# The opening of a hybrid decoder layer: six PSUM banks, finer waits, and two norm folds on GpSimd

**Profiler page.** One profiled execution on the slowest core, in us unless ns is written; L12 is line 12 of the kernel. 1 busy time (PEld: TensorE's weight loads), 2 busy tenths in 40 slices (PEclk: granted clock), 3 DMA queues, 4 the chain that ended last, 5 costly groups with the idle time before them and its releaser, 6 DMA issues.

```text
span 1890.5 us, 36316 instructions
## 1 busy us (share of the span) xinstructions
PE 1869.0 (99%) x14337; PEld 1826.6 (97%) x14337; DVE 1368.6 (72%) x2127; ACT 802.8 (42%) x1278; POOL 35.0 (2%) x27
## 2 busy tenths in 40 slices
PE   8999999999999999999999999999999999999997
PEld 8999999999999999998898899999999999999997
DVE  7876766766666885578888668986776667756784
ACT  6423232323445673146565646523232223354553
POOL 0000000000000000000101100000000000000000
PEclk9999999999999999999999999999999999999999
DMA  5253433344898783210100464243434433599775
GB/s 190 79 190 122 148 129 137 132 164 142 269 294 259 221 267 111 61 43 25 36 31 30 140 243 168 87 171 124 144 122 161 150 129 139 171 303 294 227 239 181
DMA packets 115308, 296.60 MB, mean 157 GB/s; under 512 B 13137, under 2 KB 44761, under 8 KB 110329
## 3 DMA queue, kind: packets, MB, share of 16 engines
q1 hardware_dynamic: 115048, 294.93, 45.8%
q10 hardware_dynamic: 144, 0.03, 0.0%
HBM read 221.25 MB, written 73.00 MB: 156 GB/s over the span
## 4 chain that ended last, share of the span: by engine, by line
PE 92%; DVE 4%; ACT 1%; issue 1%; DMA 1%; SPq 1%; DVEq 0%; ACTq 0%
PE PS L654 9%; PE PS L656 9%; PE PS L655 9%; PE PS L763 7%; PE PS L765 7%; PE PS L764 7%; PE PS L663 5%; PE PS L664 5%; PE PS L665 5%; PE PS L886 2%; PE PS L887 2%; PE PS L888 2%; PE PS L627 2%; PE PS L629 2%; PE PS L628 2%; PE PS L1077 2%
## 5 line engine op out<-in xcount | busy, mean ns | idle before, releaser
L763 PE MATMUL PS<-x_hi,w_hi 128*128 128x344 f32 x960 | 309.5, 322 | 3.7 <-DVE w_lo L2133 3.7
L765 PE MATMUL PS<-x_hi,w_lo 128*128 128x344 f32 x960 | 306.8, 320 | 0.0
L764 PE MATMUL PS<-x_lo,w_hi 128*128 128x344 f32 x960 | 306.4, 319 | 0.0
L1294 ACT ACTIVATE silu_g<-silu_g 128x344 f32<-128x344 f32 x92 | 45.0, 491 | 444.1 <-DVE silu_g L2113 259.2
L663 PE MATMUL PS<-x_hi,w_hi 128*128 128x344 f32 x640 | 204.6, 320 | 0.0
L664 PE MATMUL PS<-x_lo,w_hi 128*128 128x344 f32 x640 | 204.2, 319 | 0.0
L665 PE MATMUL PS<-x_hi,w_lo 128*128 128x344 f32 x640 | 203.7, 318 | 0.0
L2140 DVE TENSOR_TENSOR x_lo<-t_raw,x_hi 128x688 fp32r<-128x688 f32 x120 | 104.0, 867 | 114.1 <-ACT x_hi L1402 113.4
L763 PEld LDWEIGHTS PS<-x_hi,w_hi 128*128 128x128 f32 x960 | 180.3, 188 | 5.8 <-DVE w_lo L2133 4.8
L764 PEld LDWEIGHTS PS<-x_lo,w_hi 128*128 128x128 f32 x960 | 180.3, 188 | 0.8
L765 PEld LDWEIGHTS PS<-x_hi,w_lo 128*128 128x128 f32 x960 | 180.2, 188 | 0.0
(11 more groups left out here) (311 smaller groups left out, 4438.9 us busy)
## 6 DMA issues: line engine op xcount, KB each, us to landing
raw<-in_w_gu SPq DMA_DIRECT2D x88, 512.0 KB, 4.3
t_raw<-spill_h SPq DMA_DIRECT2D x238, 172.0 KB, 2.9
raw<-in_w_down SPq DMA_DIRECT2D x152, 256.0 KB, 3.6
d_raw<-in_w_down SPq DMA_DIRECT2D x44, 512.0 KB, 6.2
spill_s<-d_sum SPq DMA_DIRECT2D x22, 1024.0 KB, 5.2
raw<-spill_s SPq DMA_DIRECT2D x88, 256.0 KB, 4.5
spill_h<-T SPq DMA_DIRECT2D x22, 688.0 KB, 3.1
spill_h<-h_odd SPq DMA_DIRECT2D x22, 516.0 KB, 2.7
```

Of the source, the lines that this page charges most:

```text
L763: nc.tensor.matmul(PS[:, bank, :GW], hi[:, c], vh, start=opens, stop=False, skip_group_check=again)
L764: nc.tensor.matmul(PS[:, bank, :GW], hi[:, c], vl, start=False, stop=False, skip_group_check=again)
L765: mm = nc.tensor.matmul(PS[:, bank, :GW], lo[:, c], vh, start=False, stop=closes, skip_group_check=again)
```

**Old kernel.**

- median of 3 runs: 1889.91 us (1889.72 to 1893.48)
- the profiled execution: time, span: 1892.27 us, 1890.5 us
- TensorE busy: 1869.0 us (99%)
- VectorE busy: 1368.6 us (72%)
- ScalarE busy: 802.8 us (42%)
- GpSimd busy: 35.0 us (2%)
- granted TensorE clock, mean: 0.998
- TensorE busy in 8.40 to 13.00 us: 4.07 us
- TensorE busy in 13.00 to 20.00 us: 6.47 us
- TensorE busy in 20.00 to 28.00 us: 8.00 us
- TensorE busy in 28.00 to 32.00 us: 3.26 us

**Reference program.**

```python
D_MODEL, D_FF, EPS = 1024, 2816, 1e-6

def rms_norm(x, g):
    xf = x.astype(jnp.float32)
    r = xf * lax.rsqrt(jnp.mean(xf * xf, axis=-1, keepdims=True) + EPS)
    return (r * g.astype(jnp.float32)).astype(x.dtype)

def half_step_ffn(x, g_pre, g_post, w_gu, w_down):
    h = rms_norm(x, g_pre)
    gate, up = jnp.split(h @ w_gu, 2, axis=-1)
    y = (jax.nn.silu(gate) * up) @ w_down
    return x + 0.5 * rms_norm(y, g_post)
```

**Change tried.** The six units of the first weight pair each get a bank of their own (banks 0 to 5) in the first feed-forward block, so they wait for no evacuation; the three sums go to banks 6 and 7. The units of the second and third token group wait for each of the eight low tiles singly. GpSimd folds the squares of the first two groups, each down to one tile, in place of VectorE, and these two sums read one tile. Each sum stands one unit later in TensorE's order (the third behind the last unit), and ScalarE computes the first inverse after the third group's high parts.

```diff
+        sum_bank.update({("S", 0, g): 6 + g % 2 for g in range(NG)})
...
-        folded_twice = (("S", 0, 1), ("S", 0, 2), ("F", 0, 2), ...
+        folded_once = (("S", 0, 0), ("S", 0, 1))
+        folded_twice = (("S", 0, 2), ("F", 0, 2), ...
...
-                tiles = KT // 4 if n in folded_twice else KT // 2 if n in fold_no or n in y_fold_no else KT
+                tiles = 1 if n in folded_once else KT // 4 if n in folded_twice else KT // 2 if n in fold_no or n in y_fold_no else KT
...
-            def pair_unit(n, u, g, o, ready=lambda k: None, rank=lambda g: g):
+            def pair_unit(n, u, g, o, ready=lambda k: None, rank=lambda g: g, banks=3):
...
-                bank = (2 * r + o) % 3
-                pe.wait_ge(S["unit_evac"], u + 2 * r + o + 1)
+                bank = (2 * r + o) % banks
+                if banks == 3:
+                    pe.wait_ge(S["unit_evac"], u + 2 * r + o + 1)
...
-            def x0_ready(k):
-                if k < KT - 1:
-                    pe.wait_ge(S["x0_low"], k + 1)
-                else:
-                    pe.wait_ge(S["x_split_lo"], 1)
+            def tile_ready(g):
+                def ready(k):
+                    if k < KT - 1:
+                        pe.wait_ge(S["x0_low"], (KT - 1) * g + k + 1)
+                    else:
+                        pe.wait_ge(S["x_split_lo"], g + 1)
+                return ready
...
-            pair_unit(0, 0, 0, 0, x0_ready)
-            pair_unit(0, 0, 0, 1)
+            pair_unit(0, 0, 0, 0, tile_ready(0), banks=6)
+            pair_unit(0, 0, 0, 1, banks=6)
+            pair_unit(0, 0, 1, 0, tile_ready(1), banks=6)
             norm_sum(("S", 0, 0))
-            pe.wait_ge(S["x_split_lo"], 2)
-            pair_unit(0, 0, 1, 0)
-            pair_unit(0, 0, 1, 1)
+            pair_unit(0, 0, 1, 1, banks=6)
+            pair_unit(0, 0, 2, 0, tile_ready(2), banks=6)
             norm_sum(("S", 0, 1))
-            pe.wait_ge(S["x_split_lo"], 3)
-            pair_unit(0, 0, 2, 0)
+            pair_unit(0, 0, 2, 1, banks=6)
             norm_sum(("S", 0, 2))
-            pair_unit(0, 0, 2, 1)
             ffn(0, 0, 0, 0)
...
+            pool_seq = Seq(pool, S["pool_seq"])
+            def fold(n):
+                q = sq_bufs[sq_no[n]]
+                pool.wait_ge(S["sq_done"], norm_no[n] + 1)
+                for w in (KT // 2, KT // 4):
+                    pool_seq(nc.gpsimd.tensor_tensor(q[:, 0:w], q[:, 0:w], q[:, w:2 * w], ALU.add))
+                nc.gpsimd.tensor_tensor(q[:, 0:1], q[:, 0:1], q[:, 1:2], ALU.add).then_inc(S["y_folded" if n[0] == "F" else "sq_folded"], 1)
+            fold(("S", 0, 0))
+            fold(("S", 0, 1))
...
             gained_hi(-1, 1)
-            inverse(("S", 0, 0))
             x_square(1)
             act.wait_ge(resid_full[2], 16)
             gained_hi(-1, 2)
+            inverse(("S", 0, 0))
             x_square(2)
             inverse(("S", 0, 1))
             inverse(("S", 0, 2))
-            act.wait_ge(S["dve_seq"], 5)
+            act.wait_ge(S["dve_seq"], 4)
...
+                    if b == -1 and m < KT - 1:
+                        low.then_inc(S["x0_low"], 1)
...
+                def open_bank(v):
+                    return v % 6 if f == 0 and v < 6 else v % 3
...
             split_lo(1, 1)
-            fold(("S", 0, 0))
             gained_low(-1, 1)
+            gained_low(-1, 2)
 
             def rest_of_the_input():
-                fold(("S", 0, 1))
-                gained_low(-1, 2)
+                dve.wait_ge(S["sq_folded"], 2)
                 fold(("S", 0, 2))
```

More of the change, by code:

```diff
@@ L344, in build @@
  "pTs_done s_attc_done "
- "dve_seq cleared vecs_in w0_half x0_in x0_low y_gained y_half_scaled x_half_new x1_low "
+ "pool_seq dve_seq cleared vecs_in w0_half x0_in x0_low y_gained y_half_scaled x_half_new x1_low "
  "p_done p_read part_copied s_sum s_high s_low xn_done xs_done xs_high xs_low xp_high xp_low "
@@ L363, in build @@
             sum_bank.update({("F", b, 2): 6, ("F", b, 1): 4, ("F", b, 0): 6})
+        sum_bank.update({("S", 0, g): 6 + g % 2 for g in range(NG)})
         sum_bank.update({("S", 1, 2): 0, ("S", 1, 1): 1, ("S", 1, 0): 7})
         LAST_S1 = norm_no[("S", 1, 0)] + 1
-        folded_twice = (("S", 0, 1), ("S", 0, 2), ("F", 0, 2), ("F", 0, 1), ("S", 1, 2), ("S", 1, 1), ("F", 2, 2), ("F", 2, 1))
+        folded_once = (("S", 0, 0), ("S", 0, 1))
+        folded_twice = (("S", 0, 2), ("F", 0, 2), ("F", 0, 1), ("S", 1, 2), ("S", 1, 1), ("F", 2, 2), ("F", 2, 1))
         GAIN_F = {0: half_gain[:, 0, :], 1: vecs[:, V_GAIN["mix_post"]:V_GAIN["mix_post"] + 8], 2: half_gain[:, 1, :]}
@@ L1916, in open_gate @@
                         dve.wait_ge(S["h_ready"], 6 * FFN_STEPS * f + g + 1)
-                    nc.vector.tensor_tensor(silu_g[:, g], PS[:, v % 3, :GW], rms[:, g], ALU.mult).then_inc(S["unit_evac"], 1)
+                    nc.vector.tensor_tensor(silu_g[:, g], PS[:, open_bank(v), :GW], rms[:, g], ALU.mult).then_inc(S["unit_evac"], 1)
                 def open_up(t, g):
@@ L1925, in open_up @@
                         dve.wait_ge(S["odd_out"], 16 * FFN_STEPS)
-                    nc.vector.tensor_tensor(h_of[t][:, g], PS[:, v % 3, :GW], rms[:, g], ALU.mult).then_inc(S["unit_evac"], 1)
+                    nc.vector.tensor_tensor(h_of[t][:, g], PS[:, open_bank(v), :GW], rms[:, g], ALU.mult).then_inc(S["unit_evac"], 1)
                 def open_gated(t, g):
```

**After the run.** Change in run time: +0.59%.

| | before | changed |
|---|---|---|
| median, 5 runs each | 1890.99 us (1889.72 to 1893.48) | 1902.41 us (1900.85 to 1903.35) |
| ratio of the times, 95% interval | | 1.0059 (1.0048 to 1.0070) |
| span of the profiled execution | 1890.5 us | 1901.1 us |
| mean granted TensorE clock | 0.998 | 0.994 |

What follows compares the result with a forecast made beforehand. TensorE, busy 99% of the span, was taken as the bound, so only its own chain counts. About 3.2 us freed in the opening, mostly returned as a new wait, left some 0.3 us: 1889.6 us, range 1887.4 to 1891.8.

Steps and rivals of the forecast that it cites:

- let GpSimd pay for the first two folds: Opening: three GpSimd additions per fold take about 6.2 us; first sum ready at about 20.7 us, TensorE hardly waiting.
- The way to a slower end: Opening: GpSimd's folds take twice as long beside VectorE, first sum 6 us late, about 1895.5 us; chance of slower 0.06.
- The gain handed back: Before the second weight pair: third sum behind the last unit, TensorE idles over 3 us; only some 0.3 us remain.
- The work taken off TensorE: Opening: shorter first and second sums and no 0.74 us wait for the third tile's low parts free about 3.2 us.

**Why the prediction was wrong.**

The prediction was 1889.6 us, within 0.2% of before; the measured 1902.41 us is 0.59% slower.

**The main cause, and the step that failed.** The prediction let GpSimd pay for the first two folds, priced them at 6.2 us each from a GpSimd subtraction in the kernel before, and found the first one ready in time, at about 20.7 us (its own terms, 14.3 and 6.2, make 20.5). The price was right: the three additions took 3.17, 1.80 and 1.09 us and ended at 20.2 us. The step that failed is that it charged this to GpSimd alone and put the cost to VectorE at nothing, without a reason. VectorE makes the low token tiles with instructions that read two operands from SBUF, and each of the six that met a GpSimd addition waited for it to end: 3.4 us in place of 0.57 at the longest. TensorE, which needs these tiles, starved, with waits of up to 2.60 us; the first units of the second weight pair started at 48.05 us in place of 38.64. With the folds put back on VectorE and all else left changed, the kernel took 1893.67 us: 8.7 us of the loss go back to GpSimd's additions. With the additions alone put into the kernel before, on data that nobody uses, it took 1900.86 us against 1890.25; there TensorE still waited for a whole group's tiles at once, and stood still for 10.18 us. With fills, which read nothing, in their place it took 1890.78 us, as before.

The Trainium skill states this rule on its page "SBUF — State Buffer", section "Who interferes with whom": a VectorE instruction with two SBUF inputs contends with a GpSimd instruction that reads SBUF, not with one that only writes it; the ports that the two share are an exclusive lock, and the order of issue decides who blocks. The traces agree: additions stretched eight low tiles from 3.98 to 13.85 us, fills left them at 3.98, and cutting the additions into pieces shortened the longest low tile from 3.4 to 1.25 us. No run here tries a VectorE instruction with a single SBUF input.

**The way to a slower end.** The prediction named GpSimd's folds taking twice as long beside VectorE, for 1895.5 us. Contention it was, but on the other engine: the folds took what was forecast and VectorE's tiles took longer. It also stopped at the delay of the first sum, which was not the path. That sum's input was ready at 20.2 us, and TensorE asked for it only at 29.75 us, as the tiles ahead of it were late.

**The gain handed back.** The prediction said that the third sum behind the last unit would leave TensorE without work for over 3 us, until the third weight tile's low part, and that the second pair would start at 38.2 to 38.5 us (its own terms, the sum's end at 34.6 to 34.9 and 3.32 us for the steps behind it, make 37.9 to 38.2). The wait came out: 3.46 us in the changed kernel, 3.47 with the folds on VectorE, where the second pair started at 38.82 us. The mechanism was right; what it costs was mis-sized. In both traces the wait was followed by 3.4 us at half clock, which the sum left out; by estimate half of that, 1.7 us, is lost. With the folds on VectorE and this sum put back ahead of the last unit, the wait split into 1.15 and 1.40 us, the clock stayed at 1.00, the second pair started 0.6 us sooner, and the kernel took 1890.34 us in place of 1893.67. Of these 3.3 us, 2.2 are there at 80 us in the two traces, about as much as 0.6 and 1.7 make. The rest arises later, where the two programs agree; the trace with the sum last has one more stretch at half clock there, near 1091 us.

**The work taken off TensorE.** The prediction counted 3.2 us freed and 0.3 us left. The best arrangement tried here, 1890.34 us, is level with the kernel before (ratio 0.9998, 0.9988 to 1.0008). In its trace the first store of token sums is issued 1.1 us earlier than before (79.22 against 80.35 us), so something of the saving exists, but it does not show in the time.

The two parts, 8.7 us for GpSimd's additions and 3.3 us for the moved sum, make up the measured loss of 11 to 12 us.

**What to carry to other kernels.**

Before an elementwise job is moved to an idle GpSimd, check whether VectorE runs instructions with two SBUF inputs on the critical path in that time. Look for VectorE instructions of one form whose durations differ, because the block shows as busy time and not as a wait. If GpSimd must read SBUF there, cut its work into short instructions (this gave back some 5 of the 11 us, in one run), or leave it writes alone. When a sum is moved behind the last piece of work, check what hangs on it: here TensorE's empty time of 3.5 us was followed by 3.4 us at half clock.

**What the runs showed of the hardware that was not expected.**

- The block goes both ways. A GpSimd addition of 1376 elements that began 0.11 us behind a two-input VectorE fold took 4.46 us in place of 3.17.
- A lead in the opening is not always kept to the end. Holding the clock up with small unused matmuls in TensorE's gaps won 2.75 us by 88 us, and the span was the same in the end. The traces differ later on by single stretches of about 3.4 us at half clock, some 1.7 us each (half of 3.4, an estimate). In that run one follows a wait of 2.07 us at 1669.58 us. Near 1090 us the kernel before has one without any wait, behind a run of small matmuls; the best arrangement (folds on VectorE, third sum ahead of the last unit) runs the same matmuls there and has none. What sets these stretches was not tried, and they are as large as the effects of single moves in the opening.
- Not every gap costs clock. Behind waits of 1.15 to 1.62 us it stayed at 1.00; behind the waits of 3.46 and 3.47 us it fell to 0.50 in each of the three traces that have one. Near 2 us it went either way: a wait of 1.87 us was followed by the fall at 506 us in the kernel with unused additions, and by none at 493.5 us in the best arrangement. The Trainium skill's page "TensorE: Matmul & The Clock Gate", section "HAM oscillation — how this bites in real kernels", describes such a fall behind waits for DMA; the long waits here, for VectorE's low parts, agree.
